# Two-layer trunk on eight cores: the next sequence's projections emitted between retention steps, with a six-slot weight ring

**Trace summary.** The page is one execution under the profiler, slowest core; times in us unless marked ns, Lnnn a source line. Parts: engine busy times, 40 slices in busy tenths (PEclk is TensorE's granted clock), DMA queues, the critical chain, the costliest instruction groups (busy, mean ns, idle before and its releaser), DMA issues.

```text
span 958.8 us, 13337 instructions; the slowest of 8 cores (950.8 to 958.8 us)
## 1 busy us (share of the span) xinstructions
PE 752.6 (78%) x4456; PEld 440.7 (46%) x4526; DVE 330.1 (34%) x707; ACT 262.6 (27%) x515; POOL 74.9 (8%) x86
## 2 busy tenths in 40 slices
PE   1635582777779889669999999399887499999996
PEld 1422241444335445325565565256553255655566
DVE  2234443244536612244442111520442534421113
ACT  5422322443233312233331000333012333321002
POOL 0110000000100111111110001101001100000000
PEclk9877785799879979889999999689999799999998
DMA  5999712110650099999999555936539988860003
GB/s 166 143 147 174 107 44 87 46 44 1 81 74 1 11 150 156 155 152 152 150 147 136 90 88 89 167 54 93 84 47 119 162 117 112 107 89 1 1 1 132
DMA packets 104596, 92.91 MB, mean 97 GB/s; under 512 B 1950, under 2 KB 102098, under 8 KB 104530
## 3 DMA queue, kind: packets, MB, share of 16 engines
q0 software_dynamic: 97472, 78.65, 60.8%
q1 hardware_dynamic: 7058, 13.41, 4.3%
HBM read 165.45 MB, written 5.24 MB: 178 GB/s over the span
## 4 chain that ended last, share of the span: by engine, by line
PE 67%; DMA 10%; DVE 10%; issue 5%; ACT 5%; SPq 1%; DVEq 0%; POOL 0%; ACTq 0%; POOLq 0%
PE ps L290 60%; DMA ring_u<-l_w_in 5%; DMA ring_u<-l_w_mod 2%; DMA xo_u<-xoth 2%; DVE ntmp_u L313 2%; PE ps L298 1%; PE ps L994 1%; DMA xst_u<-xin 1%; PE ps L676 1%; ACT mst_u L326 1%; DVE onorm_u L319 1%; ACT junk_u L310 1%; PE ps L467 1%; SPq L331 1%; DVE Sfp_u L322 1%
## 5 line engine op out<-in xcount | busy, mean ns | idle before, releaser
L290 PE MATMUL ps<-hT_u,ring_u 128*128 128x256 bf16 (+1 forms) x1381 | 236.8, 331 | 26.6 <-ACT hT_u L310 15.1
L290 PEld LDWEIGHTS ps<-hT_u,ring_u 128*128 128x128 bf16 x1408 | 139.4, 99 | 119.0 <-issue 31.7
L290 PE MATMUL ps<-aT_u,ring_u 128*128 128x256 bf16 (+1 forms) x1008 | 165.9, 325 | 5.1 <-DVE aT_u L313 4.0
L290 PEld LDWEIGHTS ps<-aT_u,ring_u 128*128 128x128 bf16 x1024 | 99.1, 98 | 70.5 <-issue 4.5
L290 PE MATMUL ps<-ring_u,hT_u 128*128 128x512 bf16 x373 | 92.1, 405 | 22.2 <-ACT hT_u L310 13.5
L313 DVE TENSOR_TENSOR aT_u<-rtmp_u,ps 128x512 bf16<-128x512 f32 (+1 forms) x128 | 71.0, 554 | 104.4 <-PE ps L290 82.3
L322 DVE SCALAR_TENSOR_TENSOR xT_u<-ps,mod_u,xT_u 128x512 f32<-128x512 f32 x64 | 39.5, 617 | 188.2 <-PE ps L290 146.6
L310 ACT ACTIVATE nsq_u<-xT_u 128x768 bf16<-128x768 f32 x40 | 33.0, 841 | 243.6 <-DVE xT_u L322 242.5
L310 ACT ACTIVATE rtmp_u<-ps 128x512 f32<-128x512 f32 (+1 forms) x128 | 62.7, 490 | 110.7 <-PE ps L290 108.0
L290 PEld LDWEIGHTS ps<-ring_u,hT_u 128*128 128x128 bf16 x384 | 39.3, 103 | 70.4 <-issue 33.1
L290 PE MATMUL ps<-ring_u,scT_u 128*2 128x512 bf16 x192 | 53.8, 430 | 2.6 <-DMA ring_u<-l_w_mod 1.5
(11 more groups left out here) (141 smaller groups left out, 672.0 us busy)
## 6 DMA issues: line engine op xcount, KB each, us to landing
ring_u<-l_ffn_w POOLq DMA_DIRECT2D x32, 1024.0 KB, 20.1
ring_u<-l_w_mod POOLq DMA_DIRECT2D x24, 1024.0 KB, 18.2
ring_u<-l_w_in POOLq DMA_DIRECT2D x14, 1024.0 KB, 20.5
xst_u<-xin SPq DMA_DIRECT2D x6, 512.0 KB, 12.2
xo_u<-xoth SPq DMA_DIRECT2D x6, 512.0 KB, 3.9
ring_u<-l_w_out POOLq DMA_DIRECT2D x4, 768.0 KB, 13.6
y<-ytok_u SPq DMA_DIRECT2D x6, 512.0 KB, 2.7
ns<-Sfp_u SPq DMA_DIRECT2D x4, 512.0 KB, 4.2
```

The costliest lines, as they stand in the source:

```text
L290: inst = e.matmul(out_ap, l, r, start=(i == 0), stop=(i == n - 1))
```

**Old kernel.**

- time, median of 2: 959.84 us (958.41 to 961.26)
- profiled execution, its own time: 959.84 us
- span of the profiled execution, slowest core (core 2): 958.8 us
- spans of all cores: 950.8 to 958.8 us
- TensorE busy: 752.6 us (78%)
- VectorE, ScalarE busy: 330.1 us, 262.6 us
- mean granted TensorE clock, core 2: 0.907
- chain that ended last: TensorE 67%, DMA 10%, VectorE 10%, issue 5%, ScalarE 5%

**Task.**

```python
proj = h @ w_in
q, k, v, g, u, z = jnp.split(proj, [...], axis=-1)
...
def step(s, inp):                      # chunks of 128 tokens
    qi, ki, vi = inp
    scores = einsum("bhid,bhjd->bhij", qi, ki) * decay_mask
    inner = einsum("bhij,bhje->bhie", scores, vi)
    cross = einsum("bhid,bhde->bhie", qi, s) * q_decay
    s_new = chunk_decay * s + einsum("bhjd,bhje->bhde", ki * k_decay, vi)
    return s_new, inner + cross
...
o = o * rsqrt(mean(o * o) + EPS)
ret_out = silu(g) * o
zf = layernorm(gelu(z)); gm_out = gelu(u) * (gmlp_ws . zf + b)
out = concat([ret_out, gm_out]) @ w_out
```

**Patch.** Buffers for q, k and v get a second copy. The projection of a tile becomes a generator with five steps, and `zip_emit` emits a step of retention and a step of the next sequence's projection in turn: sequence 1 beside retention 0, the latent tiles beside retention 1 (ahead of the other tokens). The transposes of q and k take a bank of the projection's rotation. The ring has six slots, not eight, and the blocks of z, u, g come in that order.

```diff
-NSLOT = 8
+NSLOT = 6
...
-    add_blocks(W[(0, "in")], D, 0, 4096, 512)
+    add_blocks(W[(0, "in")], D, 0, 2048, 512)
+    add_blocks(W[(0, "in")], D, 3584, 4096, 512)
+    add_blocks(W[(0, "in")], D, 3072, 3584, 512)
+    add_blocks(W[(0, "in")], D, 2048, 3072, 512)
...
-    ksc = sb(PA, "ksc", [128, 2, 2, 512], BF16)
-    v_tok = sb(PA, "v_tok", [128, 2, 1024], BF16)
...
+    ksc2 = sb(PA, "ksc", [128, 2, 2, 2, 512], BF16)
+    v_tok2 = sb(PA, "v_tok", [128, 2, 2, 1024], BF16)
...
+    KSC = [ksc2[:, i] for i in range(2)]
+    VT = [v_tok2[:, i] for i in range(2)]
...
-    def passA_tile(t, tt_i):
+    def passA_tile(t, tt_i, sq):
+        ksc, v_tok, qT, kT, qdT = KSC[sq], VT[sq], QT[sq], KT[sq], QDT[sq]
...
         inproj(lhs, ["hT0", "hT1"], wq, ev_q)
+        yield
...
         inproj(lhs, ["hT0", "hT1"], wk, ev_k)
+        yield
...
             inproj(lhs, ["hT0", "hT1"], wv_, ev_v)
+            yield
-        transposes(PK[4], ...
+        bq = nextbank()
+        transposes(PK[bq], ...
...
-    for seq in range(2):
+    def seq_inproj(seq):
         for tt_i in range(2):
-            passA_tile(2 * seq + tt_i, tt_i)
-        interleave(retention(seq, False), [])
-        stage(f"ret{seq}")
+            yield from passA_tile(2 * seq + tt_i, tt_i, seq % 2)
+
+    for _ in seq_inproj(0):
+        pass
+    zip_emit(retention(0, False), seq_inproj(1))
+    stage("ret0")
+    zip_emit(retention(1, False), seq_inproj(2))
+    stage("ret1")
     others_A(0)
...
-    for tt_i in range(2):
-        passA_tile(4 + tt_i, tt_i)
-    interleave(retention(2, True), [])
+    for _ in retention(2, True):
+        pass
     ring_done(4)
...
+    wz = ring_get()
+    wu = ring_get()
     wg0 = ring_get()
     wg1 = ring_get()
-    wu = ring_get()
-    wz = ring_get()
```

More of the change, by code:

```diff
@@ L518, in _build @@
     k_tok = sb(PA, "k_tok", [128, 512])
-    ksc = sb(PA, "ksc", [128, 2, 2, 512], BF16)
-    v_tok = sb(PA, "v_tok", [128, 2, 1024], BF16)
-    qT = sb(PA, "qT", [128, 4, 256], BF16)
-    kT = sb(PA, "kT", [128, 4, 256], BF16)
-    qdT = sb(PA, "qdT", [128, 2, 4, 256], BF16)
+    ksc2 = sb(PA, "ksc", [128, 2, 2, 2, 512], BF16)
+    v_tok2 = sb(PA, "v_tok", [128, 2, 2, 1024], BF16)
+    qT2 = sb(PA, "qT", [128, 2, 4, 256], BF16)
+    kT2 = sb(PA, "kT", [128, 2, 4, 256], BF16)
+    qdT2 = sb(PA, "qdT", [128, 2, 2, 4, 256], BF16)
+    KSC = [ksc2[:, i] for i in range(2)]
+    VT = [v_tok2[:, i] for i in range(2)]
+    QT = [qT2[:, i] for i in range(2)]
+    KT = [kT2[:, i] for i in range(2)]
+    QDT = [qdT2[:, i] for i in range(2)]
     PT = sb(PA, "PT", [128, 2, 4, 128], BF16)
@@ L563, in ev_k @@
             for d in range(2):
-                tt(ksc[:, tt_i, d, :], PS[bk][:, :], KD[:, d, :], OP.mult, [PK[bk], "KD"], [f"ksc{tt_i}"])
+                tt(ksc[:, tt_i, d, :], PS[bk][:, :], KD[:, d, :], OP.mult, [PK[bk], "KD"], [f"ksc{sq}{tt_i}"])
         inproj(lhs, ["hT0", "hT1"], wk, ev_k)
+        yield
         for hv, wv_ in enumerate((wv0, wv1)):
             def ev_v(bk, hv=hv):
-                cp(v_tok[:, tt_i, hv * 512:(hv + 1) * 512], PS[bk][:, :], [PK[bk]], [f"v{tt_i}h{hv}"], eng=("act" if hv == 0 else "dve"))
+                cp(v_tok[:, tt_i, hv * 512:(hv + 1) * 512], PS[bk][:, :], [PK[bk]], [f"v{sq}{tt_i}h{hv}"],
+                   eng=("act" if hv == 0 else "dve"))
             inproj(lhs, ["hT0", "hT1"], wv_, ev_v)
-        transposes(PK[4], [(PS[4][:, h * 128:(h + 1) * 128], q_tok[:, h * 128:(h + 1) * 128], 128) for h in range(4)], ["q_tok"])
+            yield
+        bq = nextbank()
+        transposes(PK[bq], [(PS[bq][:, h * 128:(h + 1) * 128], q_tok[:, h * 128:(h + 1) * 128], 128) for h in range(4)], ["q_tok"])
         ls = slice(tt_i * 128, (tt_i + 1) * 128)
-        ps4v = PS[4][:, :].rearrange("p (h n) -> p h n", h=4)
-        cp(qT[:, :, ls], ps4v, [PK[4]], [f"qT{tt_i}"], eng="act")
+        psqv = PS[bq][:, :].rearrange("p (h n) -> p h n", h=4)
+        cp(qT[:, :, ls], psqv, [PK[bq]], [f"qT{sq}{tt_i}"], eng="act")
         for d in range(2):
-            tt(qdT[:, d, :, ls], ps4v, qdec[:, d, :, :], OP.mult, [PK[4], "qdec"], [f"qdT{tt_i}"])
-        transposes(PK[5], [(PS[5][:, h * 128:(h + 1) * 128], k_tok[:, h * 128:(h + 1) * 128], 128) for h in range(4)], ["k_tok"])
-        cp(kT[:, :, ls], PS[5][:, :].rearrange("p (h n) -> p h n", h=4), [PK[5]], [f"kT{tt_i}"], eng="act")
+            tt(qdT[:, d, :, ls], psqv, qdec[:, d, :, :], OP.mult, [PK[bq], "qdec"], [f"qdT{sq}{tt_i}"])
+        bkk = nextbank()
+        transposes(PK[bkk], [(PS[bkk][:, h * 128:(h + 1) * 128], k_tok[:, h * 128:(h + 1) * 128], 128) for h in range(4)], ["k_tok"])
+        cp(kT[:, :, ls], PS[bkk][:, :].rearrange("p (h n) -> p h n", h=4), [PK[bkk]], [f"kT{sq}{tt_i}"], eng="act")
+        yield
     Sfp4 = Sfp[:, :, :].rearrange("p (d h) e -> p d h e", d=2)
@@ L582, in retention @@
     def retention(seq, is_sample):
+        sq = seq % 2
+        ksc, v_tok, qT, kT, qdT = KSC[sq], VT[sq], QT[sq], KT[sq], QDT[sq]
         for c in range(2):
@@ L590, in emit @@
                 return inst
-            p.op("pe", emit, reads=[f"kT{c}", f"qT{c}"], writes=[PK[bk]])
+            p.op("pe", emit, reads=[f"kT{sq}{c}", f"qT{sq}{c}"], writes=[PK[bk]])
             tt(PT[:, c, :, :], PS[bk][:, :].rearrange("p (h n) -> p h n", h=4), Mmask[:, :, :], OP.mult,
@@ L599, in emit @@
                 return e.matmul(PS[bk][:, 256:512], ksc[:, 1, 1, h * 128:(h + 1) * 128], v_tok[:, 1, h * 256:(h + 1) * 256], start=True, stop=True)
-            p.op("pe", emit, reads=["ksc0", "ksc1", "v0h0", "v0h1", "v1h0", "v1h1"], writes=[PK[bk]])
+            p.op("pe", emit, reads=[f"ksc{sq}0", f"ksc{sq}1", f"v{sq}0h0", f"v{sq}0h1", f"v{sq}1h0", f"v{sq}1h1"], writes=[PK[bk]])
             if is_sample:
@@ L630, in emit @@
                     return inst
-                p.op("pe", emit, reads=[f"PT{c}", f"v{c}h0", f"v{c}h1", f"qdT{c}", "Sin_bf", "S1_bf"], writes=[PK[bk]])
+                p.op("pe", emit, reads=[f"PT{c}", f"v{sq}{c}h0", f"v{sq}{c}h1", f"qdT{sq}{c}", "Sin_bf", "S1_bf"], writes=[PK[bk]])
                 for hh in range(2):
```

**Outcome.** Run time stayed within half a per cent, down by 0.43%.

The changed kernel takes 956.01 us (median of 20 runs; the kernel before, timed beside it, 959.27 us, median of 19). The ratio is 0.9957, 95% interval 0.9944 to 0.9971: faster by 0.4%, some 4 us.

What follows compares the result with a forecast made beforehand. Pass A was taken as bound by one dependence chain at a time, retention's small matmul groups waiting for evictions. From 959.8 us, 8 for the first pair and 5 for the second (7 less 2) gave 947 us, range 937 to 957.

Steps and rivals of the forecast that it cites:

- The overlap itself: Pass A, projection groups put between retention steps: gains of 8 and 7 us, 2 given back, 13 us in all.
- first pair of stages: Pass A, retention 0 and the next projection: 37 us in series become 28 to 30 us, a gain of about 8.
- the second: Retention 1 grows from 22 to about 29 us; 14 us of sample projection behind the other tokens go away: gain 7.
- 2 given back: The 3.06 us state add and 1.23 us cast now stand ahead of the sample retention's VectorE work: 2 us lost.
- Up to 3 us may be lost: Start of the first FFN (MLP): six slots cost the prefetch of two output blocks; little slack, up to 3 us lost.
- The slack itself: Ahead of the first FFN (MLP): its first block had landed by 422.51 us, its matmuls begin at about 426 us.
- The worst case that the forecast named: Loads behind the output projection fall two blocks behind, about 7 us each; the FFN (MLP) waits 14 us: 961 us.

**Why the prediction was wrong about the size of the gain.**

The forecast was 947 us; the kernel takes 956.01 us (959.27 before, ratio 0.9957). The overlap brings what was forecast, and some 9 of its 13 us are lost again to a term that was priced too low and left out of the sum: the change pays for its second buffers with two of the eight slots of the weight ring. Two more weight loads then stand ahead of the first MLP, and TensorE waits for them. Shown from both sides: with the overlap and a ring of eight slots the kernel takes 946.4 us (0.9866 of the kernel before), and with the six-slot ring and the new block order alone, without the overlap, 968.53 us (1.0097). The product is 0.996, the measured ratio within the intervals.

- **The overlap itself, forecast 13 us: right.** It was added up from a gain of 8 us for the first pair of stages, 7 for the second, and 2 given back. Retention 0 and the next projection went from 37 to 28 us (28 to 30 forecast), retention 1 with the latent projection in it takes 31 us (about 29 forecast), the latent retention grew from 19 to 21 us (2 forecast), and on the mean core pass B starts 12.5 us earlier. That the mean core ends the output projection even 14.8 us earlier was not forecast: the further 2.3 us come within pass B and the output projection, where every kernel with the new order of the z, u and g blocks gains about 2 us, the one without the overlap too. Small matmul groups that had waited for evictions, at 0.64 of the clock, now have 1.7 us projection groups between them; the granted clock of the first overlapped stretch is 0.95.
- **"Up to 3 us may be lost" to the smaller ring: the step that failed.** The forecast knew that two output blocks lose their prefetch and looked at the right place, the start of the first MLP. It gave the loss a size without working it out, and left it out of the sum. It measured 9.3 us with the ring and the block order alone, and 9.6 us between the overlap with six slots and with eight. The stream of loads behind pass B was already back to back, 5.9 us a load at a DMA share of 1.11, so two more loads lengthened it by 11 us (82.2 us against 71.1 us from its restart to the first MLP block, on the slowest cores). The new order of the blocks gave back 2.9 us of that (a restart at 328.14 us against 331.00 us, with the small ring and the order alone), because the slots of z and u fall free ahead of those of g: on the mean core the loads restart 54 to 55 us behind the start of pass B with the new order and 59 us with the old one, whatever the ring. Against the other 8 us stood only about 4 us of slack, from the landing of the last modulation block ahead of the MLP, at about 414.1 us, to its use at 418.09 us. The slack itself the forecast had seen, some 3.5 us for the first MLP block; what it did not do was to set two loads against it.
- **What was not in the sum at all: the clock.** While the modulation groups waited 3.21, 2.07 and 1.16 us for their blocks, TensorE fell to the lower of its two levels, 1.2 GHz, and each group took 3.57 us instead of 1.89: three times 1.68 = 5.0 us beside 6.4 us of idle time on the slowest core; from 394 to 412 us the granted clock is 0.50. With the ring of eight slots, where nothing waits, the same groups take 1.89 us. The Trainium skill, "TensorE: Matmul & The Clock Gate", Part 1, says that an idle TensorE is throttled to half its clock and released by activity; the trace agrees, with 0.64 granted over the 37 us ahead of the MLP after the change, 0.91 before it and 0.90 with the ring of eight.
- **The worst case that the forecast named was the real mechanism.** It had the ring put the loads two blocks behind, priced at 14 us for a total of 961 us, and kept that out of the sum. The measured price is 9 us: the two blocks lengthen the stream by 11 us, the earlier restart and the slack take about 7 of them, and the slower matmuls told above are added to what is left.
- **The wait is for weights, and their rate did not change.** With the overlap, six slots and four of the stream's 1 MB loads left out, the kernel takes 945.6 us (0.9857); the kernel before without them takes 960.49 us, no faster. The weights arrive at 153 GB/s after and 155 GB/s before (counted in bf16) in the stretch ahead of the MLP. The Trainium skill, "DMA: Bandwidth & Descriptors", Bandwidth, gives about 358 GB/s for a core when both cores of an HBM domain stream; two output blocks of 1.5 MB each as float32 would then take an estimated 8.8 us by that page, where this stream took 11 us for its two further loads (10.7 us on the mean core).

The slowest core pays more than the mean: from the end of the output projection to the MLP the cores needed 44.9 to 48.5 us before and 47.7 to 56.9 us after. Why some cores' loads fall further behind than others' was not tried and stays open.

**What to carry to other kernels.**

Buffers for an overlap come out of something. If they come out of a prefetch ring, count the loads that fall behind the next restart of the stream, times the spacing of the issues there, and set against it the slack from landing to use at the first use that has little of it. Put the difference into the sum. Where an older buffer is dead by the time a new one is written, let them share the room: here that kept the ring whole and turned 0.4% into 1.3%.

**What the runs showed of the hardware.**

While TensorE waited 3.21, 2.07 and 1.16 us for loads between groups of eight matmuls, it ran these groups at 1.2 GHz (3.57 us against 1.89, granted clock 0.50), so on this core the waits cost nearly twice their idle time: 6.4 us idle and 5.0 us of slower matmuls. And the mean spacing of the loads was the same with 12 and with 14 of them in the stream: 5.9 us on the slowest cores, and 69.2 and 79.9 us for the whole stream on the mean core, 5.8 and 5.7 us a load, each time at a DMA share of 1.11 on the slowest core.
